# An encoder layer on eight cores: projections of raw, turned x, with the layer norm put behind them

## The chip, the cores and the metric

The kernel runs on the 8 cores of one Trainium2 chip. Each core owns 32 of the 256 prompt tokens and 128 of the 1024 sample tokens and computes the keys and values of all 1280 tokens for itself, so the cores don't talk to each other. The metric is the device time of the slowest core in microseconds, the median of several runs.

## What is computed

One encoder layer with two sub-layers, for a prompt and a sample sequence. Only the first projection is touched by the change:

```python
u = _layer_norm(x) * (1 + sc1) + sh1          # sc1, sh1: rows of mod = silu(c) @ w_ada + b_ada
h = u @ w_in                                  # 1024 -> 1184 columns
q_a, k_a, v_a, q_lat, kv_lat, k_rope = jnp.split(h, offs, axis=-1)
...                                           # rms norms, rotary, two attentions, w_out
x = _layer_norm(alpha * x + g1 * mix, ln1_g, ln1_b)
f = (jax.nn.silu(u2 @ w_gate) * (u2 @ w_up)) @ w_down
return _layer_norm(alpha * x + g2 * f, ln2_g, ln2_b)
```

`_layer_norm(x)` is (x - mean) / sqrt(var + 1e-6) over 1024 columns. Everything is float32.

## The kernel before

**Precision.** Every large product is made of three: each factor is split in a high part (fp32r, a rounded float32, by a ScalarE copy) and a low part (by a VectorE subtraction), and TensorE adds high x high, high x low and low x high (`three`, lines 349 to 351).

**Tiles.** The 1280 tokens are ten slots of 128: slots 0 and 1 are the prompt, 2 to 9 the sample; a core's own tokens stand at the start of slots 0 and 2. Each slot's x (128 x 1024, 0.5 MB) is loaded into a ring of three buffers (`load_x`, line 823), VectorE makes mean and variance (`x_stats`, lines 1235, 1236), ScalarE the root (`root_x`, line 946), VectorE the normalised x in place (`x_hat`, lines 1242, 1243), TensorE transposes it in eight 128x128 blocks (`x_t`, over `unit`, line 366), ScalarE copies the high part out of PSUM (`u_hi`, line 956) and VectorE makes the low part from PSUM (`u_lo`, line 1273). In what follows `kv(s, j)` is the three matmuls of slot s with rows 128 j to 128 j + 127 of w_in (416 columns: keys, values, latent, rotary key), `q_in(j)` the six for the queries of slot 2; the prompt's queries go by plain float32 matmuls of 32 columns in pairs (line 439).

**Modulation.** silu(c) @ w_ada is made from 24 loads of 1 MB (`load_ada`, line 834; `ada`, line 396, eight matmuls each) in four groups: loads 0 to 3 give 1 + sc1, loads 4 to 7 give sh1. A group's sums get their bias (`mod_rows`, line 1252), are transposed (`mod_t`) and become columns (`mod_cols`, lines 1260 to 1264). `split_in(j)` (ScalarE, line 964) and `in_lo(j)` (VectorE, line 1292) split the rows of w_in, scaled by 1 + sc1, for the prompt, the sample and the queries. sh1 @ w_in is added at the end: `shift_rows` (line 418, 64 matmuls) makes rows of it, `shift_h` and `shift_l` are their parts, and `add_shift` (line 410) adds them by two matmuls with a row of ones to each product. Loads 4 to 7 use two buffers in turn (`ada_place`, line 276): load 6 waits until `ada(4)` has run, load 7 for `ada(5)`.

**Order.** The order is written out by hand, engine by engine. TensorE runs `x_t` of slots 0 to 2 and ada 0 to 3, then a loop over j with kv of slots 0 to 2, queries, and ada 4 to 7 from j = 4 on; then `mod_t(1)`, the shift rows, the corrections of slots 0 to 2; then steps s = 3 to 11, each with one slot's 24 matmuls while there are slots, its correction, transpositions of finished keys (`kt`, tables `KT_STEP`), some `ada`, the transposition of slot s + 2, and parts of the queries. ScalarE takes a slot's product out of PSUM (`take_kv`, line 974, tables `TAKE_STEP`) with squares and roots for the rms norms, and splits keys (`keys_hi`); VectorE scales (`key_norms`, lines 1298 to 1307) and splits (`keys_lo`, line 1313); GpSimd rotates (`keys`, from line 1697, and `queries`, from line 1733). `hkv`, the evicted product, is a ring of two, the rotated keys of three. SyncE issues all loads in one order, waiting before those that reuse a buffer. The attention (first scores at line 568), the output projection and the FFN (pieces split at lines 1092 and 1472) follow and aren't changed.

The three-matmul product and the buffer rule of the modulation's weights:

```python
pe.matmul(out, a[0], b[0], start=start, stop=False)
pe.matmul(out, a[0], b[1], start=False, stop=False)
return pe.matmul(out, a[1], b[0], start=False, stop=stop)
...
if n < 4:
    return n, 0, None
if n < 8:
    return 2 + n % 2, 1 + (n - 4) // 2, n - 2
```

## Time and profile before

| | us |
|---|---|
| median of 3 runs | 425.94 (425.63 to 446.27) |
| the profiled execution's own time | 425.29 |
| its span on core 5, the slowest | 423.5 |
| spans of the eight cores | 412.0 to 423.5 |
| mean granted TensorE clock of core 5 | 0.955 |

The time is that of the whole execution; the span runs from the first to the last instruction of one core, and 1.8 us lie around it. The profile is of the slowest core. The clock is a share of full speed.

### The profile page before, as it was taken

How to read it: one execution, taken by the hardware profiler on the slowest of the kernel's cores; microseconds unless marked ns; L12 is line 12 of the kernel's file. 1: busy time of each engine (PE TensorE's matmuls, PEld its weight loads, DVE VectorE, ACT ScalarE, POOL GpSimd, SP SyncE). 2: the span in 40 equal slices, each digit the busy share in tenths (PEclk: the TensorE clock that was granted, in tenths of full speed). 3: DMA queues.
4: the chain of work that ended last, by engine and by line, in shares of the span. 5: the costliest groups of instructions: out<-in, count | busy, mean ns of one | idle time of the engine just before them, and what ended most of it. 6: DMA issues, size and time to landing. Idle time of an engine off the chain costs nothing.

```text
span 423.5 us, 6269 instructions; the slowest of 8 cores (412.0 to 423.5 us)
## 1 busy us (share of the span) xinstructions
PE 368.9 (87%) x2199; PEld 261.0 (62%) x2199; DVE 291.6 (69%) x523; ACT 216.2 (51%) x453; POOL 59.6 (14%) x154
## 2 busy tenths in 40 slices
PE   0649999998998879999899897788699999999991
PEld 0317674897767555776689773664476567666661
DVE  2739914689848746678666648987687688686627
ACT  2427501795355345665666624446565675575520
POOL 0000000654997410000002020000000000000000
PEclk9968999999999877999999999989989999999998
DMA  6999961670223689963004699904948767778501
GB/s 194 333 316 339 327 230 50 170 253 2 99 101 111 213 275 216 331 241 106 2 1 94 218 254 266 364 36 147 364 141 296 245 219 282 286 214 299 192 2 62
DMA packets 21631, 83.55 MB, mean 197 GB/s; under 512 B 3288, under 2 KB 4056, under 8 KB 18528
## 3 DMA queue, kind: packets, MB, share of 16 engines
q1 hardware_dynamic: 20784, 81.76, 59.1%
q0 software_dynamic: 672, 1.33, 1.3%
q8 instruction: 18, 0.29, 0.3%
q14 instruction: 13, 0.11, 0.1%
q10 hardware_dynamic: 144, 0.07, 0.1%
HBM read 82.47 MB, written 0.67 MB: 196 GB/s over the span
## 4 chain that ended last, share of the span: by engine, by line
PE 59%; DVE 17%; DMA 13%; ACT 5%; issue 3%; SPq 2%; DVEq 0%; ACTq 0%
PE banks L349 11%; PE banks L350 10%; PE banks L351 10%; DMA w_ada<-in_w_ada 8%; PE banks L366 7%; DMA piece_raw<-in_w_gu 5%; PE banks L396 4%; PE banks L765 4%; DVE piece_lo L1472 3%; PE banks L652 2%; PE banks L369 2%; PE banks L568 1%; PE banks L418 1%; PE banks L410 1%; ACT piece_hi L1092 1%
## 5 line engine op out<-in xcount | busy, mean ns | idle before, releaser
L1472 DVE TENSOR_TENSOR piece_lo<-piece_raw,piece_hi 128x1024 fp32r<-128x1024 f32 x74 | 88.4, 1222 | 24.0 <-ACT piece_hi L1092 23.6
L1092 ACT ACTIVATE piece_hi<-piece_raw 128x1024 fp32r<-128x1024 f32 x74 | 75.5, 1054 | 18.4 <-DMA piece_raw<-in_w_gu 9.1
L349 PE MATMUL banks<-piece_hi,u_t_hi 128*128 128x512 f32 x88 | 37.7, 429 | 3.8 <-DVE u_t_lo L1595 2.0
L350 PE MATMUL banks<-piece_lo,u_t_hi 128*128 128x512 f32 x88 | 35.3, 401 | 0.0
L351 PE MATMUL banks<-piece_hi,u_t_lo 128*128 128x512 f32 x88 | 35.2, 400 | 0.0
L396 PE MATMUL banks<-w_ada,silu_c 128*32 128x512 f32 x192 | 27.9, 663 | 5.3 <-DMA w_ada<-in_w_ada 5.3
L1080 ACT ACTIVATE probs_t_hi<-banks 128x512 fp32r<-128x512 f32 (+1 forms) x36 | 19.2, 572 | 25.9 <-PE banks L366 25.9
L1432 DVE TENSOR_REDUCE neg_max<-banks 128x1 f32<-128x1024 f32 (+1 forms) x20 | 21.2, 1062 | 13.3 <-PE banks L351 6.7
L366 PE MATMUL banks<-ident,x_tile 128*128 128x128 f32 x80 | 12.2, 294 | 15.8 <-DVE x_tile L1243 13.5
L349 PEld LDWEIGHTS banks<-piece_hi,u_t_hi 128*128 128x128 f32 x88 | 17.1, 194 | 14.0 <-DVE hidden L1629 5.0
L956 ACT ACTIVATE x_hat_t_hi<-banks 128x512 fp32r<-128x512 f32 x20 | 11.0, 594 | 25.7 <-PE banks L366 25.7
L1447 DVE TENSOR_TENSOR probs_t_lo<-banks,probs_t_hi 128x512 fp32r<-128x512 f32 (+1 forms) x36 | 22.3, 654 | 2.6 <-ACT probs_t_hi L1080 2.5
L349 PE MATMUL banks<-w_kv_hi,x_hat_t_hi 128*128 128x416 f32 x64 | 23.7, 370 | 0.0
L366 PEld LDWEIGHTS banks<-ident,x_tile 128*128 128x128 f32 x80 | 9.4, 149 | 22.7 <-issue 19.6
L1071 ACT ACTIVATE probs<-banks,neg_max 128x1024 f32<-128x1024 f32 (+1 forms) x20 | 19.8, 988 | 6.7 <-DVE neg_max L1432 6.5
L351 PE MATMUL banks<-w_kv_hi,x_hat_t_lo 128*128 128x416 f32 x64 | 22.5, 352 | 0.0
L350 PE MATMUL banks<-w_kv_lo,x_hat_t_hi 128*128 128x416 f32 x64 | 22.4, 350 | 0.0
L765 PE MATMUL banks<-piece_raw,u_t_prompt 128*32 128x512 f32 x176 | 21.0, 598 | 1.6 <-DVE u_t_prompt L1635 1.6
L1273 DVE TENSOR_TENSOR x_hat_t_lo<-banks,x_hat_t_hi 128x512 fp32r<-128x512 f32 x20 | 13.0, 684 | 11.5 <-ACT x_hat_t_hi L956 11.4
L366 PE MATMUL banks<-ident,probs 128*128 128x128 f32 x136 | 19.0, 276 | 0.8 <-DVE o_all L1463 0.7
L1235 DVE BATCH_NORM_STATS2 x_stats<-x_tile 128x6 f32<-128x512 f32 x20 | 13.7, 687 | 8.4 <-DMA x_tile<-in_x 8.1
L351 PEld LDWEIGHTS banks<-piece_hi,u_t_lo 128*128 128x128 f32 x88 | 17.1, 194 | 4.0
(275 smaller groups left out, 857.9 us busy)
## 6 DMA issues: line engine op xcount, KB each, us to landing
w_ada<-in_w_ada SPq DMA_DIRECT2D x24, 1024.0 KB, 7.6
piece_raw<-in_w_gu SPq DMA_DIRECT2D x44, 512.0 KB, 7.8
piece_raw<-in_w_down SPq DMA_DIRECT2D x22, 512.0 KB, 5.9
x_tile<-in_x SPq DMA_DIRECT2D x10, 512.0 KB, 6.9
w_in_raw<-in_w_in SPq DMA_DIRECT2D x8, 592.0 KB, 20.2
piece_raw<-in_w_out SPq DMA_DIRECT2D x8, 512.0 KB, 9.7
b_ada_rows<-in_b_ada SPq DMA_DIRECT2D x4, 256.0 KB, 10.9
gate<-mod_rows POOLq DMA_DIRECT2D x2, 512.0 KB, 9.0
```

Of the source, the lines that this page charges most:

```text
L349: pe.matmul(out, a[0], b[0], start=start, stop=False)
L350: pe.matmul(out, a[0], b[1], start=False, stop=False)
L351: return pe.matmul(out, a[1], b[0], start=False, stop=stop)
L366: ins = pe.transpose(out, lhs[0], ident[k0:k0 + kn_, k0:k0 + kn_])
L396: ins = pe.matmul(ADA_BANK[g][32 * q:32 * q + 32, :], silu_c[:, row, :], wada[r][:, q * 512:(q + 1) * 512], start=k == 0, stop=k == last)
L765: ins = pe.matmul(PART_BANK(c)[32 * g:32 * g + 32, :], u2p[:, 4 * pr + g, :], raws[n % RAWS][:, jj * 512:(jj + 1) * 512], start=pr == 0, s ...
L1071: act.activation(probs[n % 2][:, 0:span], SCORES[n % 2][:, 0:span], ACT.Exp, bias=negm[:, n % 4:n % 4 + 1], accum_out=rowsum[:, n:n + 1]). ...
L1080: act.activation(pt[pair % 2][0][:, 4 * b:4 * b + tiles, n % 2, :], take(name)[:, 0:tiles * P].rearrange("p (t q) -> p t q", t=tiles), ACT ...
L1092: act.activation(ring[n % RING][1][:, :], raws[n % RAWS][:, :], ACT.Copy).then_inc(S["w_hi"], 1)
L1432: dve.tensor_reduce(negm[:, n % 4:n % 4 + 1], SCORES[n % 2][:, 0:SPAN[HEADS_ALL[n][0]]], AX.X, ALU.max, negate=True).then_inc(S["maxed"], 1)
L1447: dve.tensor_tensor(lo, src, hi, ALU.subtract).then_inc(free(name), 1)
L1472: dve.tensor_tensor(lo[:, :], raw[:, :], hi[:, :], ALU.subtract).then_inc(S["w_lo"], 1)
```

## The change

x is not normalised and not transposed on the chip any more. The host gives x in a turned layout too (rows are the 1024 columns, 128 tokens wide): `x_t_first` for slots 0 to 2, in two halves of 0.75 MB, and `x_t` for slots 3 to 9. ScalarE and VectorE split this raw x straight from SBUF (`u_hi_first`, `u_lo_first`, `u_hi`, `u_lo`). x in its plain layout is still loaded for mean and variance. With W the scaled weights, a token's row of products is (x W + std * shift - mean * colsum(W)) / std: `shift_rows` now makes the rows of the shift and of the column sums (`shift_c` with both, in high and low copies), `token_columns` writes std and -mean of a slot's tokens as columns, `token_rows` transposes them, `correct` adds the product of the two by one matmul, and the eviction in `take_kv` and `queries_out` multiplies by 1/std. The first loads come in another order; slots 3 and 4 are multiplied before the first correction; ada 4 to 7 have left the loop. The tables of the steps:

```diff
-    TAKE_STEP = {3: (2,)} | {s: (s - 1,) for s in range(4, 9)} | {9: (8, 9)}
-    KT_STEP = {4: (0, 1)} | {s: (s - 3,) for s in range(5, 10)} | {10: (7, 8), 11: (9,)}
+    TAKE_STEP = {3: (2,), 5: (3,), 6: (4,), 7: (5,), 8: (6, 7), 9: (8,), 10: (9,)}
+    KT_STEP = {5: (0,), 6: (1,), 7: (2, 3), 8: (4, 5), 9: (6,), 10: (7, 8), 11: (9,)}
...
-    X_BANKS = {0: (0, 1), 1: (2, 3), 2: (4, 5), 3: (0,)}
+    def slot_of(s, turned):
+        if turned:
+            return 5 if s == 3 else 8 + 2 * (s - 4)
...
```

TensorE (eight spaces of indent are cut here and below):

```diff
         return ((0, rows_out), c0, c0 + w, (src, k0, kn_), None)
-    def x_t(s, halves=(0, 1)):
-        pe.wait_ge(S["x_hat"], s + 1)
-        for g in halves:
...
-    def add_shift(out, row):
-        for part_, last in ((shift_h, False), (shift_l, True)):
-            ins = pe.matmul(out, pick_row[:, row, 0:out.shape[0]], part_[:, 0:out.shape[-1]], start=False, stop=last)
-        return ins
+    def token_rows(s):
+        pe.wait_ge(S["cols_made"], s - 1)
+        unit(("c", s), [tr(cols_late[:, s % 2, 90:90 + P], 0, P)], (1,))
+    def correct(s):
+        st = st_early[:, s, :] if s < 3 else st_late[:, s % 2, :]
+        freed(pe, ("c", 0 if s < 2 else s))
+        return pe.matmul(KV_BANK(s)[:, 0:W_KV], st, shift_r[:, :], start=False, stop=True)
+    def correct_q(sq, half):
+        n = (OWN_P, OWN_S)[sq]
...
     pe.wait_ge(S["c_ready"], 1)
-    for s in range(3):
-        x_t(s)
-        ada(s)
-    ada(3)
+    for n in range(4):
+        ada(n)
...
-                        freed(pe, ("x", s, g))
+            pe.wait_ge(S["u_lo"], j + 1)
             for s in range(2):
-                kv(s, j)
-            if j >= 4:
-                ada(j)
+                ins = kv(s, j)
+            if j == KT - 1:
+                ins.then_inc(S["kv_first"], 1)
...
+    def tile(s, js):
+        pe.wait_ge(S["u_lo"], KT + s - 2)
+        for j in js:
+            kv(s, j)
+    columns = lambda s, g, n=P: cols_early[0:n, s, 96 - 32 * g - 6 * (s >= PSLOTS):96 - 32 * g - 6 * (s >= PSLOTS) + P]
+    tile(3, range(KT))
+    for n in (4, 5):
+        ada(n)
+    pe.wait_ge(S["q_part"], 1)
+    pe.wait_ge(S["cols_made"], 1)
+    unit(("c", 0), [tr(columns(0, 0), 0, P), tr(columns(1, 0), P, P)] + [tr(columns(0, 1 + h, OWN_P), 2 * P + h * OWN_P, OWN_P, kn_=OWN_P) for h in range(2)], (6,))
+    unit(("c", 2), [tr(columns(2, 0), 0, P)] + [tr(columns(2, 1 + h), (1 + h) * P, P) for h in range(2)], (6,))
+    for n in (6, 7):
+        ada(n)
+    mod_t(1, (1,))
+    freed(pe, ("c", 2))
+    tile(4, range(KT // 2))
     for j in range(KT):
         shift_rows(j)
-        if j in (2, 5):
-            x_t(3, (j // 3,))
-    x_t(4, (0,))
+    tile(4, range(KT // 2, KT))
     pe.wait_ge(S["shift_lo"], 1)
+    token_rows(3)
     for s in range(2):
-        add_shift(KV_BANK(s)[:, 0:W_KV], PROMPT).then_inc(S["kv_done"], 1)
+        correct(s).then_inc(S["kv_done"], 1)
     for half in range(2):
-        add_shift(bank[4 + half][:, 0:HQ], 2 + half)
-    add_shift(KV_BANK(2)[:, 0:W_KV], SAMPLE).then_inc(S["kv_done"], 1)
-    x_t(4, (1,))
+        correct_q(SAMPLE, half)
+    for s in (2, 3):
+        correct(s).then_inc(S["kv_done"], 1)
     for s in range(3, LAST):
-        if s < SLOTS:
-            for g in range(2):
...
-            pe.wait_ge(S["hkv_ready"], s - 2 if s < 5 else s - 1)
-            for j in range(KT):
-                kv(s, j)
-            add_shift(KV_BANK(s)[:, 0:W_KV], SAMPLE).then_inc(S["kv_done"], 1)
+        if s == 4:
+            token_rows(4)
+            correct(4).then_inc(S["kv_done"], 1)
+        if 5 <= s < SLOTS:
+            token_rows(s)
+            pe.wait_ge(S["hkv_ready"], s - 4 if s < 7 else s - 1)
+            tile(s, range(KT))
+            correct(s).then_inc(S["kv_done"], 1)
...
             for half in range(2):
-                pe.matmul(bank[4 + half][0:OWN_P, 0:HQ], sum_half[:, half, :], qtmp[:, 0, 0:HQ], start=True, stop=False)
-                ins = add_shift(bank[4 + half][0:OWN_P, 0:HQ], 4 + half)
+                pe.matmul(bank[4 + half][0:OWN_P, 0:HQ], sum_half[:, half, :], q_part[:, :], start=True, stop=False)
+                ins = correct_q(PROMPT, half)
...
```

SyncE, the loads:

```diff
-    def load_x(s):
-        if s >= X_RING:
-            sp.wait_ge(S["t_ready"], turn["x", s - X_RING, 1] + 1)
-        sp.dma_start(xt[s % X_RING][:, :], i["x"][s]).then_inc(x_in[s % X_RING], 16)
+    def load_x(s, turned):
+        n = slot_of(s, turned)
+        r = n % X_RING
+        if n < 6:
+            sp.wait_ge(S["u_first"], 1)
+            sp.wait_ge(S["u_lo"], KT)
+        else:
+            ss, tt = next((a, b) for a in range(SLOTS) for b in range(2) if (not b or a >= 3) and slot_of(a, b) == n - X_RING)
+            if tt:
+                sp.wait_ge(S["u_lo"], KT + ss - 2)
+            else:
+                sp.wait_ge(S["x_stat"], ss + 1)
...
-    for s in range(3):
-        load_x(s)
     for n in range(4):
         load_ada(n)
     for j in range(KT):
+        if j in (0, 3):
+            h = j // 3
+            sp.dma_start(x_first[:, 4 * h:4 * h + 4, :, :], i["x_t_first"][h]).then_inc(xa_in[h], 16)
         load_in(j)
-        if j == 3:
-            load_x(3)
-        if j == 5:
-            load_ada(4)
+    load_x(0, 0)
+    load_x(1, 0)
+    load_x(3, 1)
+    load_ada(4)
+    load_x(2, 0)
     load_ada(5)
-    load_x(4)
-    for n in range(6, KT):
-        load_ada(n)
-    for dst, src in ((sum_all[:, :], "sum_all"), (sum_half[:, :, :], "sum_half")):
-        sp.dma_start(dst, i[src]).then_inc(S["sums_in"], 16)
+    load_x(3, 0)
+    load_ada(6)
+    load_ada(7)
+    load_x(4, 1)
+    load_x(4, 0)
+    load_x(5, 1)
...
+    load_x(6, 1)
     sp.dma_start(wukv[:, :, :], i["w_ukv"].rearrange("p (h c) -> p h c", h=HEADS)).then_inc(S["ukv_in"], 16)
-    load_x(6)
-    load_x(7)
+    load_x(6, 0)
     sp.wait_ge(S["shift_sum"], 1)
     sp.wait_ge(S["in_lo"], 3 * KT)
+    sp.wait_ge(S["q_sum"], 1)
     sp.dma_start(wuq[:, :, :], i["w_uq"]).then_inc(S["uq_in"], 16)
...
-    for s in range(8, SLOTS):
-        load_x(s)
+    for s in range(7, SLOTS):
+        load_x(s, 1)
+        load_x(s, 0)
     for n in range(KT + 2, 2 * KT + ADA_RING):
         load_ada(n)
...
```

ScalarE:

```diff
+    def root_x(a, b):
+        act.wait_ge(S["x_stat"], b)
+        act.activation(stc[:, a:b, 0], mv[:, a:b, 1], ACT.Sqrt, bias=eps[:, 0:1]).then_inc(S["x_root"], 1)
+    def u_hi_first(k):
+        act.wait_ge(xa_in[k // 4], 16)
+        act.activation(u_parts[0][:, :, k, :], x_first[:, k, :, :], ACT.Copy).then_inc(S["u_hi"], 1)
...
     def u_hi(s):
-        if s == U_RING:
+        n = slot_of(s, 1)
+        act.wait_ge(x_in[n % X_RING], 16 * (n // X_RING))
+        if s < 5:
+            act.wait_ge(S["kv_first"], 1)
+        elif s == 5:
             act.wait_ge(S["q_pair"], KT // 2)
-        elif s > U_RING:
+        else:
             act.wait_ge(S["kv_done"], s - U_RING + 1)
-        for g in range(2):
-            act.activation(uh[s % U_RING][:, 4 * g:4 * g + 4, :], take(("x", s, g)).rearrange("p (q c) -> p q c", q=4), ACT.Copy).then_inc(S["u_hi"], 1)
...
+        act.wait_ge(S["cols_made"], 1 if s < 3 else s - 1)
+        act.activation(h[:, :], KV_BANK(s)[:, 0:W_KV], ACT.Copy, scale=rstd[:, s:s + 1]).then_inc(S["hkv_ready"], 1)
...
-    for s in range(3):
-        root_x(s)
-    for s in range(3):
-        u_hi(s)
+    for k in range(4):
+        u_hi_first(k)
     freed(act, ("mod", 0))
     for j in range(KT):
         split_in(j)
-        if j == 3:
-            root_x(3)
-    root_x(4)
...
+    act.wait_ge(S["q_pair"], KT // 2)
+    act.activation(q_part[:, :], bank[6][:, 0:HQ], ACT.Copy).then_inc(S["q_part"], 1)
+    root_x(0, 3)
+    for s in (0, 2):
+        token_rows(s)
+    u_hi(4)
+    root_x(3, 4)
+    root_x(4, 5)
+    u_hi(5)
     act.wait_ge(S["shift_sum"], 1)
     act.activation(shift_h[:, :], bank[1][:, 0:W_KV], ACT.Copy).then_inc(S["shift_hi"], 1)
+    act.wait_ge(S["shift_lo"], 1)
+    token_rows(3)
     for s in range(2):
         take_kv(s)
-    root_x(5)
...
             act.wait_ge(S["q_sum"], 1)
             queries_out(PROMPT, OWN_P).then_inc(S["q_ready"], 1)
         for t in TAKE_STEP.get(s, ()):
             take_kv(t)
-        if s + 3 < SLOTS:
-            root_x(s + 3)
+        if 5 <= s + 2 < SLOTS:
+            root_x(s + 2, s + 3)
+        if 6 <= s + 2 < SLOTS:
+            u_hi(s + 2)
         for t in KT_STEP.get(s, ()):
             keys_hi(t)
         if s == 4:
...
```

VectorE:

```diff
-    def x_hat(s):
-        x, r = xt[s % X_RING], s % 4
-        dve.wait_ge(S["x_root"], s + 1)
-        dve.wait_ge(S["x_stat"], s + 1)
-        link(dve.reciprocal(std[:, r, :], std[:, r, :]))
-        dve.tensor_scalar(x[:, :], x[:, :], mv[:, r, 0:1], std[:, r, :], ALU.subtract, ALU.mult).then_inc(S["x_hat"], 1)
...
+    def token_columns(a, b):
+        dve.wait_ge(S["x_stat"], b)
...
+                dve.wait_ge(S["t_ready"], turn["c", a - 2] + 1)
+            out = cols_late[:, a % 2:a % 2 + 1, :]
+        dve.wait_ge(S["x_root"], 1 if b == 3 else b - 2)
+        link(dve.reciprocal(rstd[:, a:b], stc[:, a:b, 0]))
+        link(dve.tensor_copy(hi2[:, a:b, :], stc[:, a:b, :]))
+        dve.tensor_tensor(out[:, :, 98:100], stc[:, a:b, :], hi2[:, a:b, :], ALU.subtract)
+        for c in (96, 100):
+            ins = dve.tensor_copy(out[:, :, c:c + 2], hi2[:, a:b, :])
+        ins.then_inc(S["cols_made"], 1)
...
+    def u_lo_first(k):
+        dve.wait_ge(S["u_hi"], k + 1)
+        dve.tensor_tensor(u_parts[1][:, :, k, :], x_first[:, k, :, :], u_parts[0][:, :, k, :], ALU.subtract).then_inc(S["u_lo"], 1)
     def u_lo(s):
-        for g in range(2):
-            src = take(("x", s, g)).rearrange("p (q c) -> p q c", q=4)
-            dve.wait_ge(S["u_hi"], 2 * s + g + 1)
...
+    def scale_prompt_x(half):
...
+    x_stats(0)
+    u_lo(3)
+    x_stats(1)
+    x_stats(2)
+    token_columns(0, 3)
+    x_stats(3)
+    u_lo(4)
+    x_stats(4)
     mod_rows(1)
     mod_cols(1)
     freed(dve, ("mod", 1))
     shift_columns()
-    x_hat(4)
-    u_lo(3)
+    token_columns(3, 4)
...
     for s in range(3, LAST):
-        if s + 3 < SLOTS:
-            x_stats(s + 3)
-        if s + 2 < SLOTS:
-            x_hat(s + 2)
-        if s + 1 < SLOTS:
-            u_lo(s + 1)
-        early = {4: 0, 9: 6}.get(s)
+        if 5 <= s + 2 < SLOTS:
+            x_stats(s + 2)
+        if 6 <= s + 2 < SLOTS:
+            u_lo(s + 2)
...
```

GpSimd:

```diff
+    pool.memset(cols_early[:, :, :], 0.0).then_inc(S["early_zero"], 1)
+    pool.wait_ge(S["ada_used"], KT)
+    pool.memset(cols_late[:, :, :], 0.0).then_inc(S["late_zero"], 1)
...
```

## Rows read from the trace of the kernel before

**Rows 1.** The page: TensorE's busy time, and two costly groups with their mean ns.

```profile
PE 368.9 (87%) x2199; PEld 261.0 (62%) x2199; DVE 291.6 (69%) x523; ACT 216.2 (51%) x453; POOL 59.6 (14%) x154
...
L1472 DVE TENSOR_TENSOR piece_lo<-piece_raw,piece_hi 128x1024 fp32r<-128x1024 f32 x74 | 88.4, 1222 | 24.0 <-ACT piece_hi L1092 23.6
...
L1092 ACT ACTIVATE piece_hi<-piece_raw 128x1024 fp32r<-128x1024 f32 x74 | 75.5, 1054 | 18.4 <-DMA piece_raw<-in_w_gu 9.1
```

**Rows 2.** Windows of core 5: length, busy us of each engine, PE clock, DMA share, GB/s.

```profile
0.00:25.00 25.00, 7.98 (x52) 4.00 (x56) 11.49 (x23) 6.93 (x12) 0.89 (x10) 0.97 0.86 270
...
25.00:65.00 40.00, 36.10 (x204) 25.07 (x200) 25.31 (x53) 15.85 (x26) 0.00 (x0) 0.89 0.87 292
...
73.00:100.00 27.00, 24.40 (x138) 21.48 (x139) 21.65 (x57) 20.76 (x85) 14.51 (x49) 1.00 0.55 175
...
100.00:134.00 34.00, 34.00 (x196) 26.61 (x198) 25.84 (x61) 16.13 (x64) 29.37 (x56) 1.00 0.27 94
...
134.00:156.00 22.00, 17.38 (x138) 11.45 (x130) 14.56 (x36) 10.27 (x30) 7.64 (x26) 0.86 0.64 209
```

**Rows 3.** The chain of waits up to the first scores: start us, us, what.

```profile
6.00 18.76 DMA w_ada<-in_w_ada
...
26.80 0.70 DVE mod_rows_sb L1252
...
27.54 1.13 PE banks L366 x4
...
29.37 0.64 ACT w_kv_prompt_hi L964
...
43.16 1.04 PE banks L396 x8
...
44.22 8.50 DMA w_ada<-in_w_ada
...
60.76 0.19 PE banks L350
...
73.35 2.09 PE banks L410 x10
...
114.24 1.02 PE banks L366 x8
...
155.98 0.21 PE banks L568
```

**Rows 4.** Groups of 60 to 156 us by form: busy us, mean ns, idle before.

```profile
L1273 DVE TENSOR_TENSOR x_hat_t_lo<-banks,x_hat_t_hi 128x512 fp32r<-128x512 f32 x14 | 9.1, 684 | 9.3 <-ACT x_hat_t_hi L956 9.3
...
L366 PE MATMUL banks<-ident,x_tile 128*128 128x128 f32 x56 | 8.1, 280 | 2.3 <-DVE x_hat_t_lo L1273 2.3
...
L1235 DVE BATCH_NORM_STATS2 x_stats<-x_tile 128x6 f32<-128x512 f32 x10 | 6.9, 688 | 0.2
...
L418 PE MATMUL banks<-w_in_raw,shift_columns 128*32 128x416 f32 x64 | 6.2, 515 | 0.0
...
L1243 DVE TENSOR_SCALAR x_tile<-x_tile,x_mean_var,x_std 128x1024 f32<-128x1024 f32 x6 | 5.0, 838 | 0.2
...
L1298 DVE RECIPROCAL k_norms<-k_norms 128x3 f32<-128x3 f32 x10 | 1.7, 171 | 6.9 <-ACT k_norms L980 6.9
```

**Rows 5.** The modulation weight's tile, 0 to 170 us: landing times of its loads.

```profile
DMA to landing us min/median/max: 5.9/8.1/18.8
```

**Rows 6.** Timeline: GpSimd's first key operation; ScalarE's first two evictions in take_kv.

```profile
74.03 0.52 ACT L974 ACTIVATE h_kv<-banks 128x416 f32<-128x416 f32 x1 [1.36 <-PE banks L410]
...
76.09 0.50 ACT L974 ACTIVATE h_kv<-banks 128x416 f32<-128x416 f32 x1
...
77.25 0.32 POOL L1697 TENSOR_TENSOR k_tmp<-k_scaled,rope_tables 128x64 f32<-128x64 f32 x1 [4.13 <-DVE v_hi_lo L1307]
```

**Rows 7.** Timeline of VectorE: the same operation alone and beside GpSimd's long ones.

```profile
92.46 0.35 DVE L1305 SCALAR_TENSOR_TENSOR latent_f<-h_kv,k_norms,gain_lat 128x128 f32<-128x128 f32 x1
...
113.97 1.36 DVE L1305 SCALAR_TENSOR_TENSOR latent_f<-h_kv,k_norms,gain_lat 128x128 f32<-128x128 f32 x1
```

178 lines of the change are left out of this document (106 added, 72 removed).

## The prediction

> **What bounds the kernel now.** I read the page first: TensorE is busy 87% of the span [rows 1]. The windows then show that the time is not one stage [rows 2]. From 0 to 65 us the DMA engines are 86 to 87% busy; up to 25 us TensorE does 8 us of work. From 73 to 134 us TensorE is the fullest engine, with 34.0 of 34.0 us from 100 on, but beside it VectorE is at 76 to 80% and GpSimd, which rotates the keys and queries, at 29.4 of 34. From 156 us on comes work that the diff does not touch. So the question is when the first scores start: 155.98 us before [rows 3]. The chain of waits says what leads there: 18.8 us of weight loads for the modulation, the sums, a transposition and the columns behind it, then the projection loop, in it 8.5 us from the issue of a modulation weight to its landing, and the corrections from 73.35 on [rows 3].
>
> **The front: earlier by about 1.4 us.** Ahead of the fourth modulation weight stood 1.5 MB of x and 4.25 MB of weights. Now the 4.25 MB come first, then 0.75 MB of x, and VectorE's sum for the modulation (mod_rows(0)) is queued behind four u_lo_first, which need that x. So 0.75 MB less is awaited: 0.79 MB at 270 to 292 GB/s [rows 2] is 2.8 us, from 24.8 to 22.0. Then come four ScalarE copies of 128x384 (estimate 0.47 each, from 1.054 for 1024 columns [rows 1] and a fixed part: 1.9 us) and the last VectorE difference (estimate 0.55, from 0.684 for 128x512 [rows 4]): 24.5 us for a sum that started at 26.80. That is 2.3 us; I take 1.4, since a first-half landing in 6 KB pieces per partition isn't in the trace. The ends are 0 and 2.8.
>
> **The loop.** It ran from 30.75 to 64.86, 34.1 us. Out of it go four modulation weights (8 matmuls, 1.04 us each), one transposition unit (four, half of 1.02) and, from the rest of those waits, 0.6: 5.3 us [rows 3]. In come eight VectorE differences of about 0.55 us; four stand before the loop's first work and four in it, where TensorE waits for VectorE anyway in the first four rounds, and I count 1.0 us. It runs from 29.4 to 59.2. Then tile(3), 24 matmuls 0.19 us apart [rows 3] = 4.6 us, and ada(4), ada(5), 2.1 us: 65.9 us.
>
> **The new wait, the decisive term.** The modulation weights 4 to 7 use two buffers in turn; loads 6 and 7 need ada(4) and ada(5) executed. Before, ada(4) ended at 44.16, load 6 went out at 44.22 and arrived under the loop [rows 3, 5]. Now ada(4) ends at 64.8. A lone such load takes 5.9 us, the least of all [rows 5]: 70.7. Number 7 follows at 1.05 MB by 292 GB/s = 3.6 us: 74.3. Behind it SP issues x in its turned form and plain for slot 4, 0.5 MB and 1.8 us each: 76.1 and 77.9. VectorE has u_lo(4) and x_stats(4) queued ahead of mod_rows(1), so the sum waits for these too: 77.9, or 76.1 + copy 1.05 + difference 1.22 [rows 1] = 78.4, then statistics 2 x 0.69 [rows 4] and their aggregate, 1.6 to 80.0, mod_rows 0.7 to 80.7, transposition 1.13 (its duration after idle; eight took 1.02 in full work [rows 3]) to 81.8. TensorE has stood from about 67 with 2 to 4 us of work in it. The columns (0.7 us from the end of the transposition at 28.67 to the first weight split at 29.37 [rows 3]) and shift columns, as long, lie beside the first half of tile(4) (12 matmuls, 2.3 us). Then 64 shift matmuls 6.2 us [rows 4], the second half of tile(4) 2.3 us, which hides the eviction and sign operations, and 1.0 us for a low clock at the start (a stretch after idle has 0.86 to 0.89 granted [rows 2]; one matmul at 1.2 GHz costs twice): 93.6 us. Before, this point, the first correction, was 73.35 [rows 3]: 20.2 us later, with 48 matmuls (9.2 us) more done. If load 6 and 7 came under the loop this term would be 12 us smaller.
>
> **What is given back, and what then limits.** TensorE sheds the transpositions of slots 5 to 9 and half of 4 (80 in all are gone, eight take 1.02 us [rows 3]): 5.6 us after this point, and 14 matmuls of 0.19 us, since one correction replaces two: 2.7 us. It gains seven small units, 1.0 us. In its remaining 82.6 us up to 155.98 it waited 2.3 us for x_hat_t_lo [rows 4]. Then for TensorE alone: 93.6 + 82.6 - 9.2 - 5.6 - 2.7 + 1.0 - 2.3 = 157.4. But the prompt's query sum, ahead of tile(5) in its queue, waits for q_evac, which ScalarE reaches only after two take_kv (2.06 us each [rows 6]) and three evictions (estimate 1.0, from the same 0.5 each with less width): 99.2 instead of 94.7, 4.5 us. That gives 161.9, + 6 us: the low end if nothing else waits.
>
> The other engines begin as late, and their work was not done meanwhile: take_kv(0) needs the correction. GpSimd's first key rotation moves from 77.25 [rows 6] to about 97.0, as late as everything, and it had 51.5 us of work from 73 to 156 [rows 2]. VectorE had 62.1 us of work in the 83 us from 73 to 156 [rows 2]. Of it go five x_hat (0.84: 4.2) and twelve half differences from PSUM (0.684: 8.2); in come four differences of 1.22 [rows 1] and five times six small operations of about 0.17 (the reciprocal of k_norms [rows 4]), 5.1: 59.0 us. At the same share as before, 0.75, that takes 79 us from 97.0: scores at 176, + 20 us. The step from one plain and one turned x per slot also doubles its loads: w_uq and two weights, 2.75 MB, are now issued after q_sum (101 us), with x for slot 7 behind them: 3.75 MB at 292 GB/s, landing at about 115.5, and ScalarE's and VectorE's queues both stop at it (root_x(7), x_stats(7)) before take_kv and key_norms of slots 3 and 4. tile(7) needs take_kv(5) (a bank), tile(8) take_kv(6). Following these waits by hand I get tile(7) at 129 and tile(8) at 145, where they were 107.6 and 120.5, and scores at 180: + 24 us. Between + 6, + 20 and + 24 I take + 20, the VectorE share, nearest to measured rows. Sum: profiled 425.3 (span 423.5 + 1.8) + 20 = 445.3 us. The median of the runs shown is 0.6 above the profiled time, which I leave out.
>
> **A rule that speaks against the change.** VectorE's small latent_f operation, reading SBUF, took 0.35 us while GpSimd stood or did short work and 1.36 us beside GpSimd's long query operations; the differences that read PSUM kept 0.684 [rows 7]. The Trainium skill (GPSIMD Engine Reference, Specifications) has VectorE and GpSimd share their SBUF interfaces, with contention for VectorE instructions with two SBUF inputs. The trace agrees. The change turns u_lo from a PSUM source into one with two SBUF inputs; were each of four held by 1.0 us as this row was, the sum would be up to 4 us more, 449. I keep that in the range.
>
> **Rivals.** (a) The stage recovers: TensorE is the bound again as it was from 100 to 134, VectorE and GpSimd work without gaps, + 6 us, 431. For it: 34.0 of 34.0 us. Against: the three queues wait for each other over rings of two (h_kv) and three, and VectorE was idle a quarter of the time. (b) All waits in full plus low clock in several gaps: + 24 to + 32, 449 to 457. For it: x for slot 7 behind 2.75 MB, two key units in s = 7 ahead of the query units in three banks. (c) Faster: loads 6 and 7 don't cost, because the shift rows start right behind ada(5) as if the weights were there. This decides at one point: if mod_rows(1) starts before about 69 us. Then the corrections stand at 81.6, 12 us sooner, TensorE alone reaches the scores at 145 to 146, - 10: 415 us. Against: the order in the diff and the two buffers. (d) The matmul of std and mean rows costs more than the one it replaces: 14 matmuls, even at double time + 2.7 us; it would not decide.
>
> **How the numbers follow.** The forecast, + 12 to + 24 (437 to 449), has 0.66; (a), with a spread of 428 to 436, 0.15; (b) 0.14; (c) 0.05. Of (a) 0.03 lies above 2%, so slower by over 2% (over 434.5; 2% is about what a measurement of this kernel can tell from no change) is 0.83, within 2% 0.12, faster 0.05. The range leaves out (c), the low tip of (a) and the upper tip of (b): 431 to 456.
>
> **What would show it.** Right: TensorE idle between about 67 and 81 us with waits for w_ada, then for mod_rows_sb; mod_rows(1) behind x_stats(4); first corrections near 93; tile(7) late behind an x_tile load; GpSimd's first k_tmp near 97. Wrong: mod_rows(1) before 72 us, a loop that ends after 64, or scores before 160. If the scores start near 176 but the span doesn't follow, the stage behind had slack that I have ruled out.

## The result and the profile after

Changed, the kernel takes 459.15 us (median of four runs, 457.39 to 460.04), the kernel before 426.82 in the same job (median of four, 425.63 to 446.27). The ratio is 1.0775, 95% interval 1.0741 to 1.081: slower by 7.75%, about 33 us. Forecast were 445.3 us and 431 to 456: the sign was right, and the measured time lies outside the range. The profiled execution took 458.46 us, span 456.6, on core 5 as before. In some executions of any kernel here the cores of one die have a lower granted clock; such runs and dies are left out of every number below, so that some medians are over fewer cores and some kernels have two times, one (e1, h2) or none (g4, h1).

The page, the line that answers to [rows 1]: TensorE has 80 instructions less and 6.8 us more of busy time, at a share 5 points lower.

```profile
PE 375.7 (82%) x2119; PEld 258.1 (57%) x2119; DVE 289.5 (63%) x542; ACT 218.9 (48%) x457; POOL 60.9 (13%) x156
```

The windows of [rows 2] on the kernel after, same columns:

```profile
0.00:25.00 25.00, 7.74 (x32) 0.84 (x32) 2.56 (x5) 3.27 (x6) 1.49 (x11) 1.00 0.86 275
25.00:65.00 40.00, 37.35 (x196) 30.88 (x196) 27.77 (x53) 20.21 (x32) 0.00 (x0) 1.00 0.68 227
73.00:100.00 27.00, 16.39 (x111) 9.55 (x107) 9.73 (x37) 8.01 (x28) 2.72 (x8) 0.75 0.52 183
100.00:134.00 34.00, 24.04 (x90) 17.03 (x91) 21.53 (x55) 18.13 (x69) 17.80 (x46) 0.70 0.45 165
134.00:156.00 22.00, 15.97 (x55) 8.59 (x55) 12.97 (x35) 6.19 (x21) 17.52 (x31) 0.79 0.31 116
```

Up to 65 us TensorE has done as much as before (45.1 us of work, 44.1 before [rows 2]). In the three windows from 73 us on TensorE is busy 56.4 us of 83, where it was busy 75.8 [rows 2], and its granted clock is 0.70 to 0.79 where two of the three windows had 1.00. No other engine fills up in its place.

The chain of waits up to the first correction, which answers to [rows 3]: start us, us, what.

```profile
5.19 16.55 DMA x_t_first<-in_x_t_first
...
24.36 0.61 DVE mod_rows_sb L1351
...
26.84 0.64 ACT w_kv_prompt_hi L1037
...
63.74 1.90 PE banks L409 x16
65.65 0.33 SPq L877
66.02 11.06 DMA x_tile<-in_x_t
77.11 1.07 ACT x_t_hi L1014
78.20 1.23 DVE x_t_lo L1375
79.43 0.61 DVE x_stats L1321
80.07 0.70 DVE x_stats L1321
80.92 0.68 DVE mod_rows_sb L1351
81.65 1.11 PE banks L386 x4
...
86.15 5.72 PE banks L442 x64
```

Read it from the middle: TensorE ends ada(4) and ada(5) at 64.7 and 65.6; only from 64.8 on does SP issue w_ada 6 and 7 and behind them x of slot 4, which lands at 77.1; its high part, its low part and its statistics stand ahead of mod_rows_sb on VectorE, and behind that come the transposition and the shift rows. TensorE's waits from 62 to 96 us (us in total, times, longest) are the two that the prediction named:

```profile
PE banks L409 <- DMA w_ada<-in_w_ada: 6.6, 2, 4.2
PE banks L386 <- DVE mod_rows_sb L1351: 3.9, 1, 3.9
```

Two rows by line give the marks by which all runs are compared: duration min/median/max in ns, then the start of the first and of the last instruction. The correcting matmul starts at 94.2 and the first scores at 189.9, where it was 73.35 and 155.98 [rows 3]. (Before, the same row by line starts at 155.6, 0.4 us ahead of its place in the chain; the medians below use it.)

```profile
L429 PE MATMUL banks<-shift_rows,token_rows x3: 347/353/434, 94.2 to 95.0; 128*128 128x416 f32 x3
```
```profile
L601 PE MATMUL banks<-keys_t_hi,q_gqa_t x18: 283/459/797, 189.9 to 216.9; 128*128 128x512 f32 x16, 128*128 128x256 f32 x2
```

So on core 5, 20.9 us are lost ahead of the corrections and 13.1 between them and the scores; from the scores on, nothing. The cores differ by 10 us and more, so I compare medians over the eight cores of each profile: the same two rows read on every core, and the difference taken per core (the stage).

| kernel | first correction | first scores | stage | span |
|---|---|---|---|---|
| before | 73.4 | 155.8 | 82.0 | 417.9 |
| after | 92.7 | 187.1 | 94.7 | 449.0 |

+ 19.3 us ahead, + 12.7 in the stage, and 31.1 in the span.

In the stage, what waits for what (kernel after, waits from 94 to 190 us on GpSimd and on ScalarE: us in total, times, longest):

```profile
POOL k_tmp L1808 <- DVE v_hi_lo L1411: 39.0, 9, 11.0
```
```profile
ACT x_std_mean L997 <- DVE x_mean_var L1322: 16.8, 4, 6.8
```

GpSimd waited 10.6 us for VectorE's key norms before and ScalarE 2.6 us for statistics (the same view, 73 to 156 us). That is the place where the stage's loss shows; the experiments ask what causes it.

### The profile page after: what moved, and what is told of

Same layout as the page of the kernel before. It is cut to its first block, busy times and chain, and to the rows that moved or that the text cites. A ratio compares the mean times of both kernels' runs of the same rounds, so it can differ in the third digit from the quotient of the medians.

```text
span 456.6 us, 6142 instructions; the slowest of 8 cores (443.4 to 456.6 us)
## 1 busy us (share of the span) xinstructions
PE 375.7 (82%) x2119; PEld 258.1 (57%) x2119; DVE 289.5 (63%) x542; ACT 218.9 (48%) x457; POOL 60.9 (13%) x156
## 4 chain that ended last, share of the span: by engine, by line
PE 55%; DVE 18%; DMA 11%; ACT 7%; issue 4%; SPq 2%; POOL 1%; DVEq 0%; ACTq 0%
PE banks L369 11%; PE banks L370 10%; PE banks L371 10%; PE banks L386 6%; DMA piece_raw<-in_w_gu 4%; PE banks L798 4%; DMA x_t_first<-in_x_t_first 4%; PE banks L389 3%; DMA x_tile<-in_x_t 2%; PE banks L409 2%; DVE piece_lo L1580 2%; PE banks L685 2%; PE banks L601 1%; PE banks L442 1%; ACT piece_hi L1176 1%
## 5 line engine op out<-in xcount | busy, mean ns | idle before, releaser
L409 PE MATMUL banks<-w_ada,silu_c 128*32 128x512 f32 x192 | 31.9, 755 | 20.3 <-DMA w_ada<-in_w_ada 20.3
L369 PE MATMUL banks<-w_kv_hi,x_t_hi 128*128 128x416 f32 x64 | 26.0, 407 | 4.3 <-ACT h_kv L1048 4.3
L1375 DVE TENSOR_TENSOR x_t_lo<-x_tile,x_t_hi 128x1024 fp32r<-128x1024 f32 x7 | 10.2, 1456 | 24.8 <-ACT x_t_hi L1014 24.8
L798 PE MATMUL banks<-piece_raw,u_t_prompt 128*32 128x512 f32 x176 | 22.6, 640 | 2.6 <-DVE u_t_prompt L1743 2.6
L371 PE MATMUL banks<-w_kv_hi,x_t_lo 128*128 128x416 f32 x64 | 24.7, 386 | 0.0
L370 PE MATMUL banks<-w_kv_lo,x_t_hi 128*128 128x416 f32 x64 | 24.7, 385 | 0.0
L409 PEld LDWEIGHTS banks<-w_ada,silu_c 128*32 128x32 f32 x192 | 4.5, 119 | 32.0 <-DMA w_ada<-in_w_ada 18.5
L370 PEld LDWEIGHTS banks<-piece_lo,u_t_hi 128*128 128x128 f32 x88 | 16.9, 192 | 2.8
L386 PEld LDWEIGHTS banks<-ident,probs 128*128 128x128 f32 x136 | 16.0, 142 | 4.0 <-DVE o_all L1571 1.3
L1369 DVE TENSOR_TENSOR x_t_lo<-x_t_first,x_t_hi 128x384 fp32r<-128x384 f32 x8 | 4.0, 552 | 22.4 <-ACT x_t_hi L1002 22.4
## 6 DMA issues: line engine op xcount, KB each, us to landing
x_tile<-in_x_t SPq DMA_DIRECT2D x7, 512.0 KB, 10.1
```

Source lines behind the costliest of these rows:

```text
L386: ins = pe.transpose(out, lhs[0], ident[k0:k0 + kn_, k0:k0 + kn_])
L409: ins = pe.matmul(ADA_BANK[g][32 * q:32 * q + 32, :], silu_c[:, row, :], wada[r][:, q * 512:(q + 1) * 512], start=k == 0, stop=k == last)
L798: ins = pe.matmul(PART_BANK(c)[32 * g:32 * g + 32, :], u2p[:, 4 * pr + g, :], raws[n % RAWS][:, jj * 512:(jj + 1) * 512], start=pr == 0, s ...
```

## Experiments

Each kernel starts from the changed one unless it says otherwise. The diffs are cut to the main moved lines; those of f1, g1 and h1 are against the run before them (e1, f1, g1).

### The stretch ahead of the corrections

**e1: w_ada 4 to 7 back in the loop.**

```diff
             # PE
+                    if j >= 4:
+                        ada(j)
...
+            mod_t(1, (1,))
             tile(3, range(KT))
-            for n in (4, 5):
-                ada(n)
+            for j in range(KT):
+                shift_rows(j)
...
-            for n in (6, 7):
-                ada(n)
-            mod_t(1, (1,))
             freed(pe, ("c", 2))
-            tile(4, range(KT // 2))
-            for j in range(KT):
-                shift_rows(j)
-            tile(4, range(KT // 2, KT))
+            tile(4, range(KT))
             # SP
                 load_in(j)
+                if j == 5:
+                    load_ada(4)
+            load_ada(5)
             load_x(0, 0)
             load_x(1, 0)
             load_x(3, 1)
-            load_ada(4)
...
             # DVE
             x_stats(0)
+            mod_rows(1)
             u_lo(3)
+            mod_cols(1)
+            freed(dve, ("mod", 1))
+            shift_columns()
             x_stats(1)
```

> The changed kernel with one stretch put back in the order of before: the products of w_ada 4 to 7 stand inside the loop over k again (two of their loads go right behind w_in 5 and w_in 7), mod_rows(1), mod_t(1) and the shift rows come at the loop's end, and token rows and tile(4) behind them. Theory A (most of the loss ahead of the corrections is the loads and sums of w_ada 4 to 7 that stand bare behind the loop: 20.3 us of waits for w_ada and 11 us for x of slot 4): the loop ends at 60 to 62 us although it holds 10.6 us of products more, the first correction comes at 79 to 82 us instead of 94.2, the first scores at 174 to 178 instead of 189.9, the kernel takes 443 to 447 us (ratio to before 1.04 to 1.05). Theory B (TensorE has no room in the loop, or VectorE's share of work holds the stage behind whatever stands ahead): loop end at 68 or later, or first correction early and first scores still at 185 or later; kernel 453 to 459 us.

Measured: first correction 90.3 (median; 91.1 on core 5), scores 186.0, profiled time 456.9 us. The numbers are theory B's: the loop ended at 68.1, the scores came at 188.1 on core 5. Its reasons are not shown by that, since TensorE still waited. Of its waits from 26 to 94 us:

```profile
PE banks L369 <- DVE x_t_lo L1373: 2.9, 1, 2.9
PE banks L369 <- DVE w_kv_prompt_lo L1394: 2.6, 2, 2.1
PE banks L409 <- DMA w_ada<-in_w_ada: 2.0, 1, 2.0
```

w_ada 6 landed only at 54.8, since three x tiles were queued ahead of it, and tile(4) waited for its low part, whose high part stood on ScalarE behind the token rows.

**f1: both mended, and the steps of before** (the tables are e3's, below). w_ada 6 ahead of the x tiles, the token columns turned ahead of the shift rows, u_hi(4) ahead of token_rows(0).

```diff
+            load_ada(6)
             load_x(0, 0)
             load_x(1, 0)
             load_x(3, 1)
-            load_ada(6)
...
+            u_hi(4)
             for s in (0, 2):
                 token_rows(s)
-            u_hi(4)
```

> The run with w_ada 4 to 7 back in the loop, mended in two places that its profile showed (w_ada 6 landed at 54.8 us because x of three slots was queued ahead of it; x_t_hi(4) stood on ScalarE behind the token rows, which waited for the shift rows), and with the tables of before for the steps of takes and keys. w_ada 6 is loaded ahead of the x tiles, the token columns are turned ahead of the shift rows, and u_hi(4) stands ahead of token_rows(0). Theory A (the 20 us ahead of the corrections are the order of this stretch): no wait for w_ada over 1 us behind 45 us, tile(4) starts at 78 to 80 us, first correction at 82 to 85 instead of 94.2; and as the earlier steps gave 4.7 us behind it, first scores at 173 to 178, kernel 441 to 446 us. Theory B (behind the corrections the stage is held by something with a date of its own, as the loads of x): first correction at 82 to 85 and yet first scores at 182 or later, kernel 449 us or more.

Measured: ratio to before 1.0631 (1.0601 to 1.0662), first correction 91.5 (88.7 on core 5), scores 181.9. The correction and the kernel's time miss theory A; its scores are met on core 5 alone (177.7). In the loop TensorE waits 2.35 us for w_ada 7, from the loop's end at 66 us on only 0.9 and 2.8 us: what I had not counted is that tiles 3 and 4, 9.2 us, stand whole ahead of the correction.

**g1: corrections first.** The shift rows straight behind mod_t(1); tile(3) in pieces in short waits; tile(4) behind the corrections. ScalarE's and VectorE's work for slots 4 and 5 moves behind the corrections too (not shown).

```diff
             mod_t(1, (1,))
-            tile(3, range(KT))
+            tile(3, range(4))
             for j in range(KT):
                 shift_rows(j)
...
-            tile(4, range(KT))
+            tile(3, (6, 7))
             pe.wait_ge(S["shift_lo"], 1)
             token_rows(3)
             for s in range(2):
                 correct(s).then_inc(S["kv_done"], 1)
...
             for s in (2, 3):
                 correct(s).then_inc(S["kv_done"], 1)
+            tile(4, range(KT))
```

> Eight runs so far leave a stage of 89 to 92 us between the first correction and the first scores, whatever stands ahead of it (before: 82.6), and the first correction moved from 94.2 to 88.7 us at best, with tiles 3 and 4 whole ahead of it. Here w_ada 4 to 7 are in the loop, the steps are those of before, the shift rows come straight behind mod_t(1), tile(3) fills TensorE's short waits, and tile(4) stands behind the corrections, in the 5 us in which TensorE waits for the queries of the sample. Theory A (the stage is a chain of ScalarE, VectorE and GpSimd that starts with the first correction, and TensorE's products of tiles 3 and 4 ahead of it gain nothing in it and cost their whole time ahead of it): first correction at 76 to 80 us, first scores at 164 to 170, kernel 430 to 437 us. Theory B (the stage needs tiles 3 and 4 done, as the changed kernel has it): stage 97 us or more, first scores at 174 to 178, kernel 440 to 447 us.

Measured: first correction 79.9, stage 94.6, scores 174.7, kernel 444.2 and 445.0 us. Theory A was right on the date of the correction (on the median) and wrong on the stage; scores and time are where theory B put them. Two rows of its profile told why: TensorE waited 4.7 us for w_ada 7, still behind x tiles, and ScalarE took the sample's queries only after a root that waited 3.1 us (the bracket: idle before it, and for what).

```profile
PE banks L409 <- DMA w_ada<-in_w_ada: 4.7, 1, 4.7
```
```profile
91.02 0.29 ACT L999 ACTIVATE x_std_mean<-x_mean_var,eps 128x1 f32<-128x1 f32 x1 [3.12 <-DVE x_mean_var L1323]
```

**g4: g1 with five x tiles and a third bank** (the edits of f2 and f3).

> The run with the early corrections, with five x tiles and the third bank as well. Theory A (these two gain nothing, as they gained nothing alone): first scores within 2 us of the run with the early corrections alone. Theory B (now that TensorE has tile(4) behind the corrections, banks and x tiles decide): first scores 3 to 6 us earlier than there, kernel 425 to 431 us.

Measured on six cores: first correction 81.6, scores 176.4, stage 94.9. Within 2 us of g1: theory A.

**h1: g1 mended.**

```diff
             load_ada(6)
+            load_ada(7)
             load_x(0, 0)
             load_x(1, 0)
             load_x(3, 1)
-            load_ada(7)
...
             queries_out(SAMPLE, OWN_S).then_inc(S["q_evac"], 1)
+            root_x(4, 5)
+            u_hi(5)
```

> The run with the early corrections, mended in two places that its profile showed: w_ada 6 and 7 are loaded ahead of the x tiles (w_ada 7 had landed at 60.8 us and TensorE waited 4.7 us for it), and ScalarE takes the queries of the sample ahead of root_x(4) and u_hi(5), which had waited 3.1 us for VectorE's stats of slot 4. Theory A (the two stages add up: first correction, then about 89 us): first correction at 77 to 79 us on core 5, GpSimd's queries at 110 to 113, first scores at 166 to 169, kernel 434 to 439 us. Theory B (moving the correction forward only opens a wait behind it, as in the run before: stage 96 us): first scores at 173 or later, kernel 441 us or more.

Measured on four cores (spans 426.8 to 436.3): first correction 74.6, GpSimd's first query piece 112.6, scores 168.7, stage 94.1. The kernel's time is not known (the slowest of the four cores and the 1.8 us around a span make 438 us, an estimate). The correction is back to within 1.2 us of before, so all but a rest of the 19.3 us ahead of it was the order. Queries and scores are where theory A put them, but as the sum of an earlier correction and a longer stage: 94.1 lies between its 89 and theory B's 96, nearer to B.

### The stage behind the corrections

**e3: the steps of before** at which tiles are taken and keys turned.

```diff
-    TAKE_STEP = {3: (2,), 5: (3,), 6: (4,), 7: (5,), 8: (6, 7), 9: (8,), 10: (9,)}
-    KT_STEP = {5: (0,), 6: (1,), 7: (2, 3), 8: (4, 5), 9: (6,), 10: (7, 8), 11: (9,)}
+    TAKE_STEP = {3: (2,)} | {s: (s - 1,) for s in range(4, 9)} | {9: (8, 9)}
+    KT_STEP = {4: (0, 1)} | {s: (s - 3,) for s in range(5, 10)} | {10: (7, 8), 11: (9,)}
...
+                    if t == 2:
+                        pe.wait_ge(S["hkv_ready"], 5)
                     kt(t)
```

> The changed kernel with the tables of before for the step at which a tile is taken and its keys are turned (tile(3) taken in step 4 again, keys 0 and 1 in step 4, then one a step). Theory A (the later steps only delay the take of tiles 3 to 5 and so tiles 7 and 8, for which the banks must be free): tile(7) at 125 to 128 us instead of 130.8, first scores 184 to 188, kernel 452 to 457 us. Theory B (the later steps are right for the new order, since tile(3) and tile(4) have banks of their own and the queries need ScalarE first): TensorE waits longer in steps 4 and 5, first scores at 190 to 195, kernel 459 to 464 us.

Measured: 454.0 us (450.6 to 455.2), stage 90.3, 4.4 us less than in the kernel after (88.1 to 92.1 over the cores, 93.6 to 96.0 there). Theory A. In the kernel after, tile 6 is corrected at 122.56 and taken at 154.36, behind four query evictions on ScalarE; with these steps it is taken at 136.8.

**e2: key norms first** on VectorE, keys_hi ahead of root_x and u_hi on ScalarE.

```diff
                     key_norms(t)
+                if 5 <= s + 2 < SLOTS:
+                    x_stats(s + 2)
+                if 6 <= s + 2 < SLOTS:
+                    u_lo(s + 2)
+                if 5 <= s + 2 < SLOTS:
+                    token_columns(s + 2, s + 3)
                 for t in todo:
                     keys_lo(t)
...
+                for t in KT_STEP.get(s, ()):
+                    keys_hi(t)
                 if 5 <= s + 2 < SLOTS:
                     root_x(s + 2, s + 3)
```

> The changed kernel with one order changed from step 3 on: on VectorE the key norms of a step stand ahead of x_stats, u_lo and token_columns of the slot two steps on, and ScalarE takes keys_hi ahead of root_x and u_hi in the same way. Theory A (in the stage from the corrections to the scores, VectorE waits for x of slot 7, whose load is released by u_lo(6) at 114.0 and lands at 118.3, and key_norms(3), GpSimd's keys(3), tile(7) and the query units queue up behind that wait): GpSimd's fourth k_tmp starts at 113 to 118 us instead of 125.4, tile(7) at 124 to 127 instead of 130.8, first scores 184 to 187, the kernel 453 to 456 us. Theory B (the stage is held by TensorE's low clock or by ScalarE's queue, not by that wait): first scores at 188 to 192, kernel 457 to 461 us.

Measured: slower still, 467.3 and 468.9 us, stage 103.3 (cores 4 to 7). GpSimd's fourth piece started at 121.2 instead of 125.4, above the 113 to 118 expected, and then everything behind it was later: x's low parts for tiles 7 to 9 came at 124.0, 135.1 and 148.9 (121.3, 129.3 and 140.4 after). The key norms and x's arithmetic seem both to be needed early; moving one whole block ahead of the other only swaps the loser. Theory A falls, and the time is above theory B's range too.

**e4: TensorE's gaps filled** with products that nothing reads.

```diff
+            def keep_busy(n):
+
+                for _ in range(n):
+                    pe.matmul(bank[1][:, P:512], wkv[0][:, 0, 0:P], wkv[0][:, 0, 0:384], start=True, stop=True)
...
                 if s == 4:
+                    keep_busy(5)
                     token_rows(4)
...
+                    keep_busy(10)
                     pe.wait_ge(S["q_evac"], 1)
```

> The changed kernel with products that nothing reads (384 columns each, into a bank not in use) put where TensorE waits between the corrections and the scores: 10 ahead of the sum of the prompt's queries, 5 ahead of token_rows(4), 8 ahead of tile(7), 6 ahead of each second query unit. They take about 0.35 us each at the full clock and fit into waits of 5.0, 3.5, 3.3 and 4.0 us. Theory A (a part of the stage's loss is the low granted clock, 0.70 in 100 to 134 us, which follows from the waits): the clock of 100 to 134 us rises to 0.85 or more, the matmuls of tiles 5 and 7 keep 0.35 us from their start, first scores 184 to 187 us, kernel 453 to 456 us. Theory B (the end of each step is set by VectorE and ScalarE, and TensorE's speed has slack): the clock rises the same, and first scores stay within 2 us of 189.9, kernel 457 to 461 us.

Measured: 459.1 us (457.2 to 461.1), scores 190.1. No gain; but the clock did not rise either, so the run doesn't tell the theories apart. I had sized the products by their duration, 0.35 us, while they follow each other at 0.17: the ten at 93.82 fill 1.73 us of a gap of which 3.1 us stay. From 100 to 134 us the granted clock is 0.73:

```profile
100.00:134.00 34.00, 26.01 (x103) 19.81 (x103) 19.17 (x52) 17.68 (x67) 15.47 (x40) 0.73 0.53 163
```

**f2: x of slot 7 early.** Five x tiles from slot 4 on, two of them where w_ada 6 lay; e3's steps.

```diff
+    m = region(75.5, 83.5)
+    xt += [m(f"x_tile{X_RING + r}", [P, D]) for r in range(2)]
...
+    X_AT = [n % 3 for n in range(9)] + [(3, 4, 0, 1, 2)[(n - 9) % 5] for n in range(9, 20)]
...
             load_x(6, 0)
+            load_x(7, 1)
+            load_x(7, 0)

             sp.wait_ge(S["shift_sum"], 1)
```

> The changed kernel with the steps of before for takes and keys, and five x tiles in place of three from slot 4 on (two more where w_ada 6 lay), both loads of slot 7 issued ahead of the wait for the queries' sum. Theory A (x of slot 7, released only by u_lo(6), holds VectorE 4 to 6 us; q_latent, GpSimd's queries and keys(4) stand behind it): x_stats(7) ends at 113 to 115 us instead of 120.9, the first GpSimd piece of the queries starts at 118 to 122 instead of 127.8, first scores at 178 to 182 instead of 185.2, kernel 446 to 450 us. Theory B (that wait is covered by another one, as the take of a tile on ScalarE): first scores at 184 to 187, kernel 451 to 455 us.

Measured: ratio 1.0656 (1.0532 to 1.0781), stage 89.1 against 90.3 (its profiled execution took 458.4 us, the fastest 450.7), queries at 127.1 on core 5. The wait for the load is gone, and x_mean_var(7) comes only 0.6 us earlier (120.29 instead of 120.92): VectorE gets there no sooner. Theory B.

**f3: a third bank** for the tiles from 5 on; e3's steps.

```diff
-    KV_BANK = lambda s: bank[(2, 3, 7, 0, 6)[s]] if s < 5 else bank[2 + (s - 5) % 2]
+    KV_BANK = lambda s: bank[(2, 3, 7, 0, 6, 2, 3, 0, 2, 3)[s]]
...
-                    pe.wait_ge(S["hkv_ready"], s - 4 if s < 7 else s - 1)
+                    pe.wait_ge(S["hkv_ready"], s - 4 if s < 7 else (4, 6, 7)[s - 7])
```

> The changed kernel with the steps of before for takes and keys, and a third bank in the ring of the tiles from 5 on (bank 0, free once tile 3 is taken), so that tile(7) waits for the take of tile 3, tile(8) for that of tile 5 and tile(9) for that of tile 6, instead of 5, 6 and 7. Theory A (TensorE waits for ScalarE's take of the tile two back, 3.3 us ahead of tile(7) and more ahead of tile(8), so TensorE has too few banks): tile(8)'s correction at 148 to 152 us instead of 156.8, first scores at 179 to 183 instead of 185.2, kernel 446 to 450 us. Theory B (ScalarE and VectorE take the tiles as late as before, whatever TensorE has ready): tiles 7 and 8 earlier, first scores within 2 us of 185.2, kernel 451 to 455 us.

Measured: ratio 1.064 (1.0555 to 1.0724), stage 90.7 (90.3 in e3), scores 183.5 (182.8). Theory B by the medians: nothing. On core 5 alone the scores came at 180.6, theory A's date, without a shorter stage over the cores. **f4**, all of f1, f2 and f3 together:

> The three together: w_ada 4 to 7 in the loop, the steps of before, five x tiles, the third bank. If the losses are separate and each is where theory A puts it: first correction 82 to 85 us, first scores 160 to 170, kernel 428 to 438 us, beside 426 before. If they cover each other (theory B of any of the three): first scores 175 to 182, kernel 442 to 450 us.

Measured: 451.9 us, ratio 1.0627 (1.0523 to 1.0731), stage 89.0, scores 180.9. The parts cover each other, as theory B has it.

**g3 and h3: TensorE's work taken out of the kernel before.** g3 shortens tiles 3 and 4, h3 tiles 3 to 9:

```diff
                     pe.wait_ge(S["hkv_ready"], s - 2 if s < 5 else s - 1)
-                    for j in range(KT):
+                    for j in range(1):
                         kv(s, j)
```

> The kernel before with the products of tiles 3 and 4 left out but for the first of eight k (42 matmuls of 0.19 us, 8 us of TensorE, gone from the stage between the corrections and the scores; the keys and values of two slots are left short). Theory A (also in the kernel before, this stage is the chain of ScalarE, VectorE and GpSimd, and TensorE's busy share of it is work that lies beside the chain; so what the change gave back there was worth nothing): first scores stay at 154 to 156 us against 156, kernel 424 to 427 us. Theory B (TensorE sets the stage in the kernel before, as its busy share says): first scores at 147 to 150, kernel 417 to 420 us.

> The kernel before with the products of tiles 3 to 9 left out but for the first of eight k: 147 matmuls of 0.19 us, 28 us of TensorE less (the keys and values of seven slots are left short). Theory A (the stage between corrections and scores is the chain through ScalarE, VectorE and GpSimd in the kernel before as well): first scores at 150 us or later against 156, kernel 420 to 427 us, and the stage from correction to scores 77 to 83 us. Theory B (TensorE, which shows 34.0 of 34 us busy from 100 to 134, sets it): first scores at 128 to 140, kernel 400 to 411 us.

Measured: g3 ratio 1.0004 (0.9955 to 1.0054), h3 ratio 1.0007 (0.9955 to 1.0058), stages 83.6 and 83.9. h3 on core 5, the same windows and columns as [rows 2]:

```profile
73.00:100.00 27.00, 15.11 (x71) 11.17 (x71) 21.14 (x56) 20.63 (x85) 14.31 (x48) 0.80 0.60 166
100.00:134.00 34.00, 25.21 (x128) 14.18 (x127) 25.66 (x62) 16.29 (x65) 29.79 (x56) 0.85 0.36 122
134.00:156.00 22.00, 15.96 (x108) 11.00 (x108) 12.92 (x31) 10.10 (x28) 6.64 (x24) 0.66 0.52 153
```

TensorE is busy 56.3 us instead of 75.8 and at a lower clock, the other three engines do what they did [rows 2] (ScalarE and GpSimd within 1 us, VectorE 59.7 us against 62.1), and the time is the same. So the tiles, which fill TensorE to 34.0 of 34.0 us, do not hold this stage: they lie beside a chain through ScalarE, VectorE and GpSimd. TensorE's other products, those of the queries among them, were left in.

**h4: the same in the changed kernel** (e3's steps, tiles 5 to 9 shortened).

> The changed kernel with the steps of before and the products of tiles 5 to 9 left out but for the first of eight k: 105 matmuls of 0.19 to 0.35 us, 20 to 37 us of TensorE less (the keys and values of five slots are left short). Theory A (the chain of the other engines sets the stage, median 90.3 us over the cores with the steps of before): stage 84 to 90 us, kernel 446 to 453 us. Theory B (TensorE's low clock, which doubles its tiles, sets it): stage 75 us or less, kernel 440 us or less.

Measured: ratio 1.0562 (1.0513 to 1.0611), stage 89.1 against 90.3. Theory A. With the granted clock at 0.60 from 94 to 134 us the stage is no longer, so the low clock on the tiles does not make it long.

That the low clock costs nothing is not shown. The 16 products of the queries with w_uq, core 5, before and after:

```profile
L369 PE MATMUL banks<-w_uq,q_lat_t x16: 486/486/510, 115.1 to 120.1; 128*128 128x384 f32 x8, 128*32 128x384 f32 x8
```
```profile
L389 PE MATMUL banks<-w_uq,q_lat_t x16: 486/762/849, 140.1 to 153.2; 128*128 128x384 f32 x8, 128*32 128x384 f32 x8
```

As medians over the cores they keep TensorE busy 5.4 us before and 5.5 in h3, but 8.3 in the kernel after, 7.3 in e3, 6.9 in h4, 6.4 in i1 and 5.9 in i2. h3 therefore doesn't test them. In the kernel after they stand between tile(7) and tile(8), in the chain to the scores, and up to 2.9 us of the stage's 12.7 can be their price; no run sets this apart.

**g2: less for VectorE** (e3's steps, x_t_lo of slots 5 to 9 on 128 of 1024 columns).

```diff
-                dve.tensor_tensor(ul[s % U_RING], xt[n % X_RING][:, :].rearrange("p (k c) -> p k c", k=KT), uh[s % U_RING], ALU.subtract).then_inc(S["u_lo"], 1)
+                ks = KT if s < 5 else 1
+                dve.tensor_tensor(ul[s % U_RING][:, 0:ks, :], xt[n % X_RING][:, 0:ks * P].rearrange("p (k c) -> p k c", k=ks), uh[s % U_RING][:, 0:ks, :], ALU.subtract).then_inc(S["u_lo"], 1)
```

> The changed kernel with the steps of before, and x_t_lo of slots 5 to 9 made for 128 of its 1024 columns only (the low parts of the rest are left out: what stands in the ring from earlier slots is multiplied in their place). VectorE has 5 to 7 us less to do between the corrections and the scores (1.23 us each, 2.7 beside GpSimd's queries). Theory A (VectorE's share of work sets the stage, as the prediction took it): the stage from the first correction to the first scores shrinks by 5 us or more, from 92.1 to 84 to 87, kernel 446 to 449 us. Theory B (the stage is a chain of waits from engine to engine, in which the low parts stand on the path once or twice): stage 89 to 92 us, kernel 450 to 454 us.

Measured: ratio 1.0604 (1.0538 to 1.0671), stage 88.2 against 90.3. The run took less away than I expected: x_t_lo keeps VectorE busy 2.8 us instead of 6.4 from 94 to 190 us (the same within 0.1 on cores 0, 5 and 6). So 3.6 us of work are worth 2.1, where the prediction's rate, work divided by 0.75, would give 4.8 (an estimate). Between the theories: VectorE's work is in part on the path, and its share of the time does not set the stage.

**h2: the queries' latent first** (h1, with the roots and the scaling for q_lat at the head of step 5).

```diff
+                if s == 5:
+                    dve.wait_ge(S["q_root"], 1)
+                    link(dve.reciprocal(qrn[:, :, :], qrn[:, :, :]))
...
                 if 5 <= s + 2 < SLOTS:
                     x_stats(s + 2)
```

> The same with one more order changed: in step 5 the roots and the scaling of the queries' latent stand at the head of ScalarE's and VectorE's lists, ahead of take_kv(4), x_stats(7), u_lo(7), token_columns(7), key_norms(4) and keys_lo(2). Theory A (GpSimd sets the second half of the stage: its 12 us of query pieces and the keys of slots 4 to 9 run nearly without a break from the first query piece on, 41 to 44 us, and that piece waits for q_lat, which stands behind slot 7's work on VectorE): the first query piece starts 4 to 7 us earlier than in the run without this, first scores 3 to 6 us earlier, kernel 3 to 6 us faster. Theory B (the takes of the tiles set it): first scores within 1.5 us of that run.

Measured on six cores: GpSimd's first query piece at 103.2, 9 us earlier than in h1; scores at 173.6, 5 us later; its one time is 446.3 us. Theory A falls: GpSimd then waits for key norms instead (core 1, from 75 us to the scores; h2 first, then h1):

```profile
POOL k_tmp L1809 <- DVE v_hi_lo L1412: 25.0, 7, 6.6
```
```profile
POOL k_tmp L1809 <- DVE v_hi_lo L1412: 15.7, 5, 6.6
```

**i1: roots late** (e3's steps). ScalarE's root_x behind keys_hi, VectorE's token_columns behind keys_lo; u_hi, x_stats and u_lo stay where they are.

```diff
             # ACT
-                if 5 <= s + 2 < SLOTS:
-                    root_x(s + 2, s + 3)
                 if 6 <= s + 2 < SLOTS:
                     u_hi(s + 2)
                 for t in KT_STEP.get(s, ()):
                     keys_hi(t)
+                if 5 <= s + 2 < SLOTS:
+                    root_x(s + 2, s + 3)
             # DVE
-                if 5 <= s + 2 < SLOTS:
-                    token_columns(s + 2, s + 3)
...
                 for t in todo:
                     keys_lo(t)
+                if 5 <= s + 2 < SLOTS:
+                    token_columns(s + 2, s + 3)
```

> The changed kernel with the steps of before and one link loosened: from step 3 on ScalarE's root_x of the slot two steps on stands behind keys_hi of its step instead of ahead of u_hi, and VectorE's token_columns of that slot behind keys_lo instead of ahead of key_norms. Theory A (what is left of the stage's loss with the steps of before, 90.3 against 82.0 us as medians over the cores, is the tie of ScalarE to VectorE within a step: ScalarE waits 14.7 to 16.8 us for x_mean_var there, 2.6 us in the kernel before, and h_kv, keys_hi and VectorE's key norms stand behind it): ScalarE's wait for x_mean_var falls under 5 us, stage 84 to 87 us, kernel 446 to 450 us. Theory B (the waits only change their names): stage 89 to 92 us, kernel 450 to 454 us.

Measured: stage 86.8 against 90.3 (84.8 to 92.0 over the eight cores, 88.1 to 92.1 in e3: six cores gained, two lost); kernel 449.7 and 455.1 us, 450.6 to 455.2 in e3. Theory A for the stage by its median; the times do not show a gain. Core 5, whose waits follow, is the core that gained most, 7.3 us. ScalarE's wait, 94 to 190 us, first e3 and then i1:

```profile
ACT x_std_mean L999 <- DVE x_mean_var L1324: 10.1, 4, 4.1
```
```profile
ACT x_std_mean L999 <- DVE x_mean_var L1324: 3.2, 2, 2.0
```

**i2: h1, i1 and f2 together.**

> The mended run with the early corrections, with the late roots and five x tiles (x of slots 5 to 7 came late there: VectorE waited 5.1 us for loads). Theory A: first correction at 75 us as there (median over the cores), stage 86 to 90 us instead of 95.8, first scores 161 to 165, kernel 428 to 434 us against 424 to 428 before. Theory B (with the early correction the stage is dated by the x tiles' arithmetic, 38 us to the queries): stage 93 us or more, kernel 436 us or more.

Measured: ratio 1.0071 (1.0034 to 1.0108), 430.9 to 433.0 us; first correction 75.8, stage 86.3, scores 162.0. Theory A: the change is brought back from 7.75% to 0.7% slower by order and buffers alone, every added product still in it. On core 5:

```profile
L438 PE MATMUL banks<-shift_rows,token_rows x3: 350/351/436, 74.9 to 75.7; 128*128 128x416 f32 x3
```
```profile
L611 PE MATMUL banks<-keys_t_hi,q_gqa_t x18: 283/426/628, 160.8 to 186.5; 128*128 128x512 f32 x16, 128*128 128x256 f32 x2
```

It does not beat the kernel before, and no run here does. The runs in one table (medians over cores, us):

| run | first correction | scores | stage |
|---|---|---|---|
| before | 73.4 | 155.8 | 82.0 |
| h3, before with tiles 3 to 9 cut short | 72.3 | 156.9 | 83.9 |
| after | 92.7 | 187.1 | 94.7 |
| e3, steps of before | 92.1 | 182.8 | 90.3 |
| h4, e3 with tiles 5 to 9 cut short | 92.2 | 180.9 | 89.1 |
| i1, e3 with late roots | 93.6 | 181.1 | 86.8 |
| h1, corrections first | 74.6 | 168.7 | 94.1 |
| i2, h1, i1 and five x tiles | 75.8 | 162.0 | 86.3 |

## Why the prediction missed

**Front and loop: right, short by 1 us.** The first weight split started at 26.84, 2.5 us earlier than before and not 1.4; mod_rows(0) at 24.36 was worked out as 24.5, and my caution of 0.9 us was not needed. The loop ended at 59.0 (59.2 forecast), ada(5) at 65.6 (65.9).

**The new wait: right.** x of slot 4 landed at 77.1 (76.1), mod_rows(1) started at 80.9 (80.0), the first correction at 94.2 on core 5 (93.6). The term was + 20.2 and measured + 20.9. That the order makes it was shown by h1, which has the same work and the correction at 74.6. But the sentence that it "would be 12 us smaller" if loads 6 and 7 came under the loop was too hopeful for that alone: e1 gained 2.4 us on the median. The rest needed the other loads behind them, and tiles 3 and 4 out of the way.

**The step that failed: "What is given back, and what then limits".** The step chose among three bounds, + 6 (TensorE), + 20 (VectorE's share) and + 24 (the hand walk), and took + 20 for being nearest to measured rows. Scores came at 189.9, + 33.9 on core 5, where + 20 meant 176. The term that fails is VectorE's share of 0.75; three things are wrong in the step.

First, the idea that TensorE's 9.2 us of tiles 3 and 4 ahead of the corrections come off the stage. This shaped the low bound, not the + 20. h3 and g3 show that TensorE's tiles are worth nothing there, in the kernel before too: 28 us out of them change the time by a ratio of 1.0007 (0.9955 to 1.0058). So the work that the change spares TensorE there did not count, and rival (a), "the bound again as it was", had no bound to return to.

Second, the VectorE share, the term taken. Its items add up to 59.7 us and not 59.0, which is 1 us in the sum. The work was priced right: from the 97.0 us of the prediction to the scores VectorE, third of the busy times, did 60.5 us.

```profile
97.00:189.90 92.90, 69.70 (x354) 47.43 (x355) 60.46 (x162) 44.89 (x164) 50.92 (x129) 0.82 0.40 149
```

That is a share of 0.65, not 0.75: dividing the work by 0.75 supposes that VectorE works at the same density wherever the queues put its waits.

Third, the walk of waits, which came to tile(7) 129 and tile(8) 145. Measured were 130.8 and 155.0. It was the nearer of the two, and I set it aside for the average. Its date for tile(7) was 1.8 us off, and it lost 10 us between the two. The timeline of TensorE in that stretch (in brackets the idle time before a group and what ended it):

```profile
130.76 0.71 PE L369 MATMUL banks<-w_kv_hi,x_t_hi 128*128 128x416 f32 x1 [3.31 <-ACT h_kv L1048]
...
145.61 2.06 PE L389 MATMUL banks<-w_uq,q_lat_t 128*128 128x384 f32 x4 [3.99 <-DVE latent_lo L1420]
148.75 5.03 PE L389 MATMUL banks<-w_uq,q_lat_t 128*32 128x384 f32 x8 [1.08 <-DVE latent_lo L1420]
155.00 0.46 PE L369 MATMUL banks<-w_kv_hi,x_t_hi 128*128 128x416 f32 x1 [0.96 <-ACT h_kv L1048]
```

tile(8) needs h_kv(6), which the new table takes in step 8, behind the four evictions of the query units on ScalarE; those wait for TensorE, which waits for banks that keys_lo of two key units frees in the same step, and whose eight products from 148.75 on take 5.03 us (all 16 took 5.4 before). e3 undid the table: 4.4 us of 12.7.

**The cause named for a wait was wrong.** I said x of slot 7 would land at 115.5 because 2.75 MB of weights stood ahead of it. It landed at 118.28, 4.24 us after an issue at 114.02, which is the end of u_lo(6) (112.76 + 1.23): the ring of three x tiles held it. And the wait was covered: f2 removed it and gained 1.2 us of stage. What i1 points to on that side is the tie between ScalarE's root and VectorE's statistics within one step (3.5 us of stage by the medians, though not on every core; ScalarE's wait from 10.1 to 3.2 us). Before, statistics ran three steps ahead; the change made it two, with two engines taking turns inside the step. The prediction priced its operations, 5.1 us, and not this.

**VectorE beside GpSimd.** u_lo with two SBUF inputs took 1.22 to 1.30 us in six of seven instances and 2.77 in one:

```profile
129.34 2.77 DVE L1375 TENSOR_TENSOR x_t_lo<-x_tile,x_t_hi 128x1024 fp32r<-128x1024 f32 x1 [1.31 <-ACT x_t_hi L1014]
```

At that time GpSimd runs its 128x1024 query pieces (from 129.13 on). The Trainium skill (GPSIMD Engine Reference, Specifications) says that such instructions contend for the shared interface; the trace agrees, in one instance of the four I allowed for, at 1.54 us instead of 1.0 each. But the small operations of token_columns were held too, which the prediction did not count: 2.09, 0.97 and 1.17 us where each takes 0.17 or less. Together that is 5.3 us of VectorE, above the 4 put beside the sum; how much of it reached the scores no run shows.

**What remains open.** 94.7 - 82.0 = 12.7 us of stage: 4.4 are the steps (e3), 3.5 the roots (i1, by medians of one execution each). 4.8 are left. Some of it is VectorE's x work (g2: 2.1, measured without the late roots, so the two may overlap), some may be the low clock on the products with w_uq (up to 2.9, part of which e3 and i1 may already have taken). In h1 the early corrections lengthened the stage from 90.3 to 94.1, and i2 took that back by late roots and x tiles together; which of the two did it was not tried. Ahead of the corrections 2.4 us of 19.3 are left in i2.

**The rivals.** (b), all waits and a low clock, came nearest: 449 to 457 against 459.2. Of its ingredients one held: the two key units in a step (e3). The load of slot 7 was covered (f2), and the low clock on the tiles cost nothing (h3, h4), while on the products with w_uq it is not settled. So its number was in part luck. The cases spanned + 6 to + 32 and the measurement was + 33: I gave the case in which all waits add up 0.14, and closed the range at 456 by cutting off its tip.

## What to carry to other kernels

An engine that is busy 34 of 34 us need not set when the stage ends. Before counting on saved work, ask who waits for its results: here the takes, norms and rotations of the keys, and taking 28 us of TensorE's tiles out told it in one run. An average of work shares carries over only if the waits do: here the share fell from 0.75 to 0.65, and the hand walk through the waits was nearer, though still short (180 against 189.9). When loads use a ring, moving their user later moves the load later: put user and load back early before touching anything else, then look at what stood between.

## What the runs showed of the hardware that I had not expected

- The low clock can come in the middle of fed work. In e4, core 5, TensorE waited 3.1 us up to 98.69 and 1.9 up to 106.24. From 107.0 the matmuls of tile 5 started 0.19 us apart, from 107.85 on 0.35 apart without a wait between them, and from 111.3 on 0.19 apart again. The granted clock is 1.00, then 0.50, then 1.00 (the column behind the five busy times):

```profile
107.00:107.80 0.80, 0.80 (x5) 0.80 (x6) 0.80 (x4) 0.00 (x0) 0.00 (x0) 1.00 0.91 215
107.90:111.20 3.30, 3.30 (x11) 3.15 (x10) 1.92 (x5) 1.67 (x3) 2.96 (x11) 0.50 0.97 281
111.30:116.00 4.70, 4.70 (x28) 4.61 (x27) 2.55 (x8) 3.44 (x16) 1.12 (x2) 1.00 0.99 287
```

- A tile's 24 matmuls take 4.6 us at 0.19 us apart and 8.3 at 0.35 (worked out from these distances), and shortening the tiles did not move the end of the stage at granted clocks of 0.60 to 0.85 (h4 and h3).
- A VectorE operation on 2 elements per partition, normally 0.17 us, took 2.09 us at 132.28 in the kernel after. It ended at 134.37, and GpSimd's query piece of 3.23 us ran from 131.11 to 134.34. Small operations in a chain were not safe from that neighbour.

```profile
132.28 2.09 DVE L1338 CAST x_std_mean_hi<-x_std_mean 128x2 fp32r<-128x2 f32 x1
```
